# A ring of five weight slots, the last additions on VectorE, and an earlier reciprocal in a hybrid-mixer plus mixture-of-experts layer

## What was changed

The ring has five slots throughout and unit n takes slot n mod 5; a unit waits for the one five before it. The pairs run in three loops of five and one last pair. In each loop units 5, 6, 7 and 10 go out in 4, 2, 2 and 2 pieces, and `first_used` has more steps for them. The last pair scatters into the usual PSUM banks without the old sum; VectorE adds as in every pair, the squares are taken from `acc`, and GpSimd makes two of the four products with the norm's weight. The final norm's weight is spread by TensorE later in the last pair. In the front the builds are made by half, the sum and the reciprocal stand between halves; the sum of squares is made in four column groups with one more product; the pooling operand is stored in the order in which TensorE reads it, and its products come after `project(7)`.

```diff
-RING = 4
+RING = 5
...
-FRONT_UNITS = 4
+FRONT_UNITS = 5
 PAIR_UNITS = 6
-TURN = 2
-LOOPS = 7
-EXTRA = 4
...
+TURN = 5
+LOOPS = 3
+LAST = TURN * LOOPS
+ROUND_UNITS = 100
+CUTS = {5: 4, 6: 2, 7: 2, 10: 2}
+EARLY = 6
...
-        def place(n):
-            return n if n <= 4 else (n - 1) % RING
         def slot(n):
-            return at(ring, place(n) * UNIT, UNIT)
+            return at(ring, (n % RING) * UNIT, UNIT)
...
-        def credit(r, t, n):
-            return base_units(r, t) + (n + 1 if n < 4 else n if n < 9 else FRONT_UNITS + n - 3)
+        def early(r, t):
+            return r * (LOOPS * EARLY) + t * EARLY
...
-            def stream(r, t, n):
-                sync.wait_ge(s.unit_used, credit(r, t, n))
-                sync.dma_start(slot(n), source(t, n)).then_inc(landed[place(n)], 16)
+            def stream(r, t, p, last=False):
+                for u in range(PAIR_UNITS):
+                    n = PAIR_UNITS * p + u
...
+                    cuts = 1 if last else CUTS.get(n, 1)
+                    for i in range(cuts):
+                        o = slice(UNIT // cuts * i, UNIT // cuts * (i + 1))
+                        if i == cuts - 1:
+                            sync.wait_ge(s.unit_used, base_units(r, t) + n + 1)
+                        else:
+                            sync.wait_ge(s.first_used, early(r, t) + ({5: 0, 6: 3, 7: 4, 10: 5}[n] + i + 1))
...
+                            sync.dma_start(slot(n)[:, o], src[:, o]).then_inc(landed[n % RING], 16)
...
-            tt(pooled[:, :, :], pooled[:, :, :], pool_p[:, :, PADT:], ALU.subtract).then_inc(s.pooled_ready, 1)
+            tt(pooled_jc.rearrange("p k (j c) -> p k j c", j=L8), in_time(pooled), in_time(pool_p, PADT),
+               ALU.subtract).then_inc(s.pooled_ready, 1)
...
+            for n, fn, sig in ((1, tsb, s.fin_m0), (2, gsb, s.fin_m1)):
+                pool.wait_ge(s.sc_added, more * (4 * PAIRS * (ROUNDS - 1)) + (4 * PAIRS - 2 + n))
+                tt(at(xn, 512 * n, 512), at(acc, 512 * n, 512), fn, ALU.mult).then_inc(sig, 1)
...
+            A(ff_b, epsc, ACT.Sqrt)
+            act.wait_ge(s.ss_part, 1)
+            A(ss_quarter, ps[:, 6, 0:TOK], ACT.Copy, scale=1.0 / 32).then_inc(s.ss_moved, 1)
...
+            def fin_square(r, n):
+                act.wait_ge(s.sc_added, r * (4 * PAIRS) + (4 * PAIRS - 2 + n))
...
+                A(act_t[n % 2], at(acc, 512 * n, 512), ACT.Square, accum_out=ff_ss[:, n:n + 1]).then_inc(s.fin_sq, 1)
...
-            fin_square(0)
-            fin_square(1)
-            fin_sqrt(0)
-            fin_square(2)
-            fin_square(3)
-            fin_sqrt(1)
-            act.wait_ge(s.fin_m1, 1)
-            act.wait_ge(s.fin_r, 2)
-            o = at(xn, 1024, 512)
-            A(o, o, ACT.Copy, scale=ff_r[:, 1:2]).then_inc(s.fin_act, 1)
+            for i, n, sig in ((0, 1, s.fin_m0), (1, 2, s.fin_m1)):
+                act.wait_ge(sig, 1)
+                act.wait_ge(s.fin_r, i + 1)
+                o = at(xn, 512 * n, 512)
+                A(o, o, ACT.Copy, scale=ff_r[:, i:i + 1]).then_inc(s.fin_act, 1)
...
-            build_gb(0)
-            scaled_sum()
-            build_gb(1)
-            scaled_root()
-            build_gb(2)
-            build_gb(3)
+            build_gb(0, 0)
+            scaled_sum()
+            build_gb(0, 1)
+            scaled_root()
+            for n in range(1, 4):
                 for r in range(2):
+                    build_gb(n, r)
...
-                for n in () if last else range(4):
+                for n in range(4):
...
-                if k == 3 or k == 5:
+                if k == 3 or k == 4:
...
-                    for m in range(2 * k - 6, 2 * k - 2):
-                        last = mm(ps[:, 6, 0:TOK], ones, sqx[:, m, :], start=(m == 0), stop=(m == NK - 1),
-                                  skip_group_check=True)
+                    for m in range(4 * k - 12, 4 * k - 8):
+                        q = m % 4
+                        last = mm(ps[32 * q:32 * q + 32, 6, 0:TOK], ones[:, 0:32], sqx[:, m, :], start=(k == 3),
+                                  stop=(k == 4), skip_group_check=True)
...
+                if k == 5:
+                    pe.wait_ge(s.ss_moved, 1)
+                    mm(ps[:, 7, 0:TOK], ones, ss_quarter, start=True, stop=True).then_inc(s.ss_x, 1)
...
-                elif p == 0 and e == 0 and k in (0, 1, 2, 5):
+                elif p == 0 and not last_pair and (e, k) in ((0, 0), (0, 1), (0, 2), (0, 5), (1, 1)):
                     last.then_inc(s.first_used, 1)
...
+                elif p == 0 and not last_pair and e == 1 and kf == 3:
+                    last.then_inc(s.first_used, 1)
...
-                def old_sum(n):
-                    mm(ps[:, SUM_BANK[n], :], ident, at(acc, 512 * n, 512), start=True, stop=False, skip_group_check=True)
-                if last_pair:
-                    down_bias()
-                    pe.wait_ge(s.fn_ready, r + 1)
-                    for n in range(3):
-                        old_sum(n)
...
-                    if kf == 4:
-                        if last_pair:
-                            pe.wait_ge(s.gu_free, 2 * T + 4)
-                            old_sum(3)
+                    if last_pair and kf == 6:
+                        pe.wait_ge(s.gu_free, 2 * T + 4)
+                        for h in range(2):
+                            last = mm(ps[:, 4 + h, :], sel16[32 * h:32 * h + 32, :], bdn[32 * h:32 * h + 32, :],
+                                      start=True, stop=True)
+                        last.then_inc(s.fn_full, 1)
+                    if kf == (6 if last_pair else 4):
                         turn_act(T, 1)
...
-                    mm(ps[:, (SUM_BANK if last_pair else SC_BANK)[n], :], scat_t[:, i * P:(i + 1) * P],
-                       ysb[:, 512 * h:512 * h + 512], start=not last_pair, stop=True,
-                       skip_group_check=True).then_inc(s.sc_full, 1)
+                    mm(ps[:, SC_BANK[n], :], scat_t[:, i * P:(i + 1) * P], ysb[:, 512 * h:512 * h + 512],
+                       start=True, stop=True).then_inc(s.sc_full, 1)
```

More of the change, by code:

```diff
@@ L244, in sem @@
             return ctx.enter_context(nc.semaphore(name))
-        ring = sb("ring", (RING + 1) * UNIT)
+        ring = sb("ring", RING * UNIT)
         acc = sb("acc", NT * D)
@@ L326, in build_program @@
         conv_z = r3(at(ring, 25600, 544), 2)
-        pooled, cgs, bgs = (r3(at(ring, 26624 + 512 * i, 512), 2) for i in range(3))
+        pooled, cgs, bgs, pooled_jc = (r3(at(ring, 26624 + 512 * i, 512), 2) for i in range(4))
+        ss_quarter = at(ring, 20480, TOK)
         n_small, n_keep = [0], [0]
@@ L373, in build_program @@
         s = Signals(sem)
-        landed = [sem(f"landed{i}") for i in range(RING + 1)]
+        landed = [sem(f"landed{i}") for i in range(RING)]
         loaded = [sem(f"loaded{i}") for i in range(FRONT_LOADS)]
@@ L469, in early_units @@
[L469 to L474, removed]
-                    else:
[L476 to L490, removed]
-                with sync.Fori(0, LOOPS) as t:
[L492 to L512, removed]
+            def stream(r, t, p, last=False):
+                for u in range(PAIR_UNITS):
+                    n = PAIR_UNITS * p + u
+                    if u < 4:
+                        src = w_gu[bass.ds(t * (4 * TURN) + (4 * p + u), 1), :, :]
+                    else:
+                        src = w_dn[bass.ds(t * (2 * TURN) + (2 * p + u - 4), 1), :, :]
+                    src = src.rearrange("e p f -> p (e f)")
+                    cuts = 1 if last else CUTS.get(n, 1)
[5 more added lines that the diff above has]
+                            sync.wait_ge(s.first_used, early(r, t) + ({5: 0, 6: 3, 7: 4, 10: 5}[n] + i + 1))
+                        if p == 0 and not last:
+                            if u == 0:
+                                sync.wait_ge(s.front_used, 3)
+                            elif u == 1:
+                                sync.wait_ge(s.yt_full, 2)
+                            elif u == 2:
+                                sync.wait_ge(s.xo_full, 8)
+                            elif u == 3:
+                                sync.wait_ge(s.front_used, 6)
+                            elif u == 4:
+                                sync.wait_ge(s.front_used, 7)
+                        if last and u in PIECES:
+                            w = UNIT // (4 if u == 3 else 8)
+                            for j, (k0, k1) in enumerate(PIECES[u]):
+                                sync.dma_start(slot(n)[:, w * k0:w * k1], src[:, w * k0:w * k1]).then_inc(
+                                    last_piece(u, j) or landed[n % RING], 16)
+                        else:
+                            sync.dma_start(slot(n)[:, o], src[:, o]).then_inc(landed[n % RING], 16)
@@ L513, in _, with all_pairs @@
+            def all_pairs(r):
+                with sync.Fori(0, LOOPS) as t:
+                    for p in range(TURN):
```

(134 more changed lines are left out.)

79 lines of the change are left out of this document (28 added, 51 removed).

## The computation

```python
x = x + mixed @ w_out[l]
x = x + moe_ffn(rmsnorm(x, norm_ffn[l]), router_w[l], router_b[l], w_gate_up[l], b_gate_up[l], w_down[l], b_down[l])
...
return rmsnorm(x, final_norm)

def expert_block(args):          # inside moe_ffn
    xb, e = args
    gu = xb @ w_gu[e] + b_gu[e]                       # 1024 -> 2048
    gate = jnp.minimum(gu[:, :D_EXPERT], SWIGLU_LIMIT)
    up = jnp.clip(gu[:, D_EXPERT:], -SWIGLU_LIMIT, SWIGLU_LIMIT)
    act = gate * jax.nn.sigmoid(SWIGLU_ALPHA * gate) * (up + 1.0)
    return act @ w_dn[e] + b_dn[e]                    # 1024 -> 1024
```

## The kernel as it stood

| what | value |
|---|---|
| time, median of 3 runs | 1048.54 us (1048.35 to 1049.82) |
| time of the profiled execution / its span | 1050.09 us / 1048.3 us |
| mean granted TensorE clock | 0.987 |
| TensorE busy | 985.5 us (94%) |
| VectorE / ScalarE busy | 273.7 us (26%) / 120.8 us (12%) |
| HBM read | 418.70 MB |
| chain that ended last | PE 64%, DMA 30%, DVE 4% |
| first expert product / last down product ends | 131.25 us / 1037.41 us |
| weight stream ends | between 1030 and 1032 us |
| last scatter product ends, last scaled output ends | 1041.9 us, 1044.4 us |

### One profiled run, no edit

One profiled execution on the slowest core, in us unless ns is written; L12 is line 12 of the kernel. 1 busy time (PEld: TensorE's weight loads), 2 busy tenths in 40 slices (PEclk: granted clock), 3 DMA queues, 4 the chain that ended last, 5 costly groups with the idle time before them and its releaser, 6 DMA issues.

```text
span 1048.3 us, 12955 instructions
## 1 busy us (share of the span) xinstructions
PE 985.5 (94%) x5484; PEld 408.9 (39%) x5484; DVE 273.7 (26%) x587; ACT 120.8 (12%) x211; POOL 47.2 (4%) x36
## 2 busy tenths in 40 slices
PE   8999999999999989899999999999999999898997
PEld 6876534343334333242424333332424243332432
DVE  6884413122222221221312222112213122112212
ACT  3334300000000000100000000000000000001002
POOL 1960000000000000000000000000000000000000
PEclk9999999999999999999999999999999999999999
DMA  9539887999999999999999999999999999999994
GB/s 346 210 129 435 344 359 322 380 438 422 437 433 429 436 425 438 429 431 435 426 438 426 435 434 428 438 424 438 429 433 435 426 438 429 431 434 428 438 414 178
DMA packets 22524, 421.33 MB, mean 402 GB/s; under 512 B 2592, under 2 KB 2720, under 8 KB 8672
## 3 DMA queue, kind: packets, MB, share of 16 engines
q1 hardware_dynamic: 20912, 417.60, 93.5%
q10 hardware_dynamic: 1280, 1.77, 0.6%
q0 software_dynamic: 304, 1.57, 0.4%
HBM read 418.70 MB, written 1.05 MB: 400 GB/s over the span
## 4 chain that ended last, share of the span: by engine, by line
PE 64%; DMA 30%; DVE 4%; ACT 1%; issue 1%; SPq 0%; DVEq 0%; ACTq 0%
PE ps L1529 22%; PE ps L1510 22%; DMA ring<-w_gu 17%; DMA ring<-w_dn 13%; PE ps L1495 6%; PE ps L1614 3%; PE ps L1276 2%; PE ps L1264 2%; PE ps L1523 1%; PE ps L1571 1%; PE ps L1544 1%; DMA xn<-x_t 1%; DVE arena L1143 1%; PE ps L1409 1%; PE ps L1301 0%
## 5 line engine op out<-in xcount | busy, mean ns | idle before, releaser
L1510 PE MATMUL ps<-ring,arena 128*64 128x512 f32 x2048 | 460.2, 605 | 25.8 <-DMA ring<-w_gu 25.7
L1510 PEld LDWEIGHTS ps<-ring,arena 128*64 128x64 f32 x2048 | 145.2, 139 | 319.6 <-issue 287.0
L1529 PE MATMUL ps<-ring,arena 128*64 128x512 f32 x1024 | 230.0, 596 | 8.3 <-DMA ring<-w_dn 8.3
L1146 DVE TENSOR_SCALAR arena<-ps 128x512 f32<-128x512 f32 x32 | 22.1, 691 | 463.7 <-PE ps L1510 463.7
L1529 PEld LDWEIGHTS ps<-ring,arena 128*64 128x64 f32 x1024 | 70.6, 137 | 144.3 <-issue 134.2
L1614 PE MATMUL ps<-arena 128*128 128x512 f32 x128 | 59.1, 605 | 13.8 <-DVE arena L1143 13.8
L1143 DVE COPY arena<-ps 64x512 f32<-64x512 f32 x32 | 22.2, 694 | 190.3 <-PE ps L1529 190.3
L1495 PEld LDWEIGHTS ps<-arena,xn 128*128 128x128 f32 x512 | 58.4, 192 | 13.4 <-issue 13.4
L1495 PE MATMUL ps<-arena,xn 128*128 128x128 f32 x512 | 61.4, 278 | 0.9 <-DVE arena L1175 0.9
L1164 DVE TENSOR_TENSOR acc<-ps,acc 128x512 f32<-128x512 f32 x60 | 41.5, 692 | 26.8 <-PE ps L1614 26.8
L1614 PEld LDWEIGHTS ps<-arena 128*128 128x128 f32 x128 | 23.0, 189 | 50.8 <-issue 47.5
(11 more groups left out here) (255 smaller groups left out, 447.6 us busy)
## 6 DMA issues: line engine op xcount, KB each, us to landing
ring<-w_gu SPq DMA_DIRECT2D x62, 4096.0 KB, 29.8
ring<-w_dn SPq DMA_DIRECT2D x29, 4096.0 KB, 26.8
ring<-w_dn SPq DMA_DIRECT2D x9, 1024.0 KB, 22.8
ring<-w_in SPq DMA_DIRECT2D x5, 1024.0 KB, 16.2
ring<-w_out SPq DMA_DIRECT2D x4, 1024.0 KB, 17.7
ring<-w_gu SPq DMA_DIRECT2D x2, 2048.0 KB, 11.4
ring<-w_gu SPq DMA_DIRECT2D x4, 1024.0 KB, 25.6
ring<-w_dn SPq DMA_DIRECT2D x1, 2048.0 KB, 22.3
```

Of the source, the lines that this page charges most:

```text
L1146: TS(gsb, ps[:, 2 + 2 * i, :], LIMIT, None, ALU.min).then_inc(s.g_ready, 1)
L1510: last = mm(ps[64 * h:64 * h + 64, 2 + 2 * e + b, :], xtg[:, k, 64 * e:64 * e + 64], r3(slot(n), 4)[:, k % 4, FE * b + 512 * h:FE * b + 51 ...
L1529: last = mm(ps[64 * h:64 * h + 64, (Y_LAST if last_pair else Y_BANK)[e], :], act_t[e][:, (kf % 4) * P + (kf // 4) * 64:(kf % 4) * P + (kf ...
```

## Timing with the edit

Run time went down by 0.63%.

| | before | after |
|---|---|---|
| time, median of 4 runs | 1049.18 us (1048.35 to 1050.04) | 1042.76 us (1042.24 to 1043.30) |
| ratio of the times, 95% interval | | 0.9937 (0.9925 to 0.9950) |
| profiled execution / its span | 1050.09 / 1048.3 us | 1042.68 / 1040.5 us |
| TensorE busy, granted clock | 985.5 us, 0.987 | 972.3 us, 0.992 |
| first expert product | 131.25 us | 127.45 us |

The kernel is 6.4 us faster. The sum of the forecast was 14.5 us, its likeliest time 1035.5 us.

What follows compares the result with a forecast made beforehand. The prediction took the expert weight stream to bound the kernel, so its idle time counts. Terms: -9.5 - 2 - 3.8 + 0.8 = -14.5 us; with some perhaps held by other waits, 1035.5 us, 8 in 10 between 1031 and 1041.

Steps and rivals of the forecast that it cites:

- The stream of expert weights sets the pace: Expert loop: DMA share 1.00 at 432 GB/s, 58.2 us of stream per pair against TensorE's 54.0; only idle stream counts.
- the 9.5 us: Start of the experts, 160 to 200 us: a fifth slot regains idle stream; 9.8 us lost there, 9.5 taken as gain.
- Later the queue is full either way, so nothing more comes from the ring.: Expert stream after its start: the five-slot ring was to bring no further gain, as the queue is full either way.
- The strongest way to be wrong: Expert loop: four queued units and ten pieces per loop slow the stream 2.6%, costing 23 us, 1057 us; slower 0.04.
- The front: Before the experts: earlier reciprocal removes TensorE's 1.9 us wait; with cheaper sum of squares and unstrided pooling operand, 2 us gained.
- The end: Last pair: dropping identity products saves 2.77 + 1.06 us; VectorE's add and one more ScalarE copy cost 0.8 us.
- The stream was said to end 6.7 us before TensorE: End of the kernel: TensorE runs its last 34 us without a wait, the weight stream ending 6.7 us before it.

## Afterwards

### Why the prediction was wrong: the stream regained its idle time and lost most of it to code loads

The measured gain is 6.4 us (1049.18 to 1042.76, ratio 0.9937, 0.9925 to 0.9950), where 14.5 was summed and 1035.5 us forecast, with 1031 us as the lower and 1041 us as the upper bound. The direction was right, the size wrong. Point by point:

**The stream of expert weights sets the pace, and its idle time lies between 160 and 200 us.** Right. With the ring at five slots throughout, the rate there went from 310 and 342 GB/s to 440 and 422, so the 9.5 us were regained: at 200 us the stream stood 13 us ahead, 3.8 of it from the earlier start of the experts.

**"Later the queue is full either way, so nothing more comes from the ring."** This is the step that failed: it put the ring's effect on the rest of the stream at nothing. The queue was full and yet the stream lost about 6 us between 200 us and its end, because five slots need a loop of five pairs (six units a pair have to come out even with the slots), and a body that long is not kept by TensorE. Its code came in again in 16 KB blocks, 29 between 288 and 1000 us where the two-pair loop had one. In bytes that is nothing: 0.48 MB, about 1.1 us at 430 GB/s. But a block goes through one DMA engine and takes 1.0 to 1.1 us of it; eight engines get them in turn, and after every eighth block the slowest was another 1.5 us behind, half as much again as the block's own 1.0 to 1.1 us; why it is more stays open. A load is complete only when the slowest of sixteen is done. The gap between the first and the last landing of a load grew from 2.2 to 8.3 us, where it had stayed at 2.2 before. The last load's first landing came 12.5 us earlier than before, its last only 6.3. Code loads for TensorE's longer loop body are the main cause of the missing gain, and that was shown both ways: the kernel before with its two-pair loop merely written out took 1053.15 us instead of 1049.06, with a gap of 6.5 us; and the kernel after with so few products that its five-pair body stayed loaded took 1035.66 us with a gap of 2.1 us, and 1042.12 us with a gap of 7.8 once small products had made the body long again. Which DMA engines take the blocks was read from the steps of the gap and from the half-busy end of the stream (a DMA share of 0.49 between 1020 and 1024 us), not from a record of the engines.

The Trainium skill, "DMA: Bandwidth & Descriptors", section "Why a DMA increments its semaphore by 16 and not by 1", says that the engines of a DMA finish independently and each adds its own one after its data. The traces agree: sixteen landings a load, up to 8.5 us apart. The Trainium skill, "Runtime: NRT & Kernel Launch", section "Instruction fetch mechanics", gives TensorE room for 2048 instructions, filled in blocks of 16 KB, and calls the cost of crossing a block mostly hidden. The blocks are there; by the records of a pair (266 products and as many weight loads in the full kernel) the two-pair body has some 1,060 of them and the five-pair body with few products 980, and both stayed loaded; five pairs with half of the products have 1,700, the kernel after has 2,660, and both were loaded anew. Waits and register instructions are not in these counts; the trace with half of the products has 332 of them in the whole kernel. So the limit lies between 1,060 and 1,700 such records here, and 1,700 was already too long though it is below 2,048. Within a body the cost was hidden from TensorE, as the Trainium skill says (a pair took it 54.0 us up to 342 us, as before the change; only at the two jumps back it stood still, for 3.7 and 3.1 us), but not from a stream that fills all DMA engines: 4.1 us for 25 more blocks in the kernel before.

**The strongest way to be wrong was named as more queued loads and more pieces at a lower rate.** A lower rate came, 430 GB/s instead of 432 between 400 and 550 us, in the main from another cause. With the pieces of the second and third turn and both jumps back taken away, the kernel after took 1043.3 us, no less than its 1042.76. In its trace the stretch from the start of the experts to the last down product was 1.7 us shorter, 0.7 of it by a smaller gap, and ScalarE waited 2.4 us longer ahead of its last copies; so by that trace pieces and turns are worth about a microsecond. The jumps stop TensorE for 3.7 and 3.1 us, but it is quicker than the stream, and its waits for weights are 8.1 us shorter than without them (30.0 instead of 38.1).

**The front was put at 2 us.** Right in size: with the old front put back the kernel took 1044.5 us, 1.7 us more. The two traces alone would have said 3.8 us (experts start at 130.2 and 126.4), but 1.0 us of that was the landing of the input, and about 1.3 us a fall of the clock in that one execution of before (with the old front put back and no such fall the experts started at 127.7 us, 2.5 us earlier, of which the input's landing explains 1.2). That leaves 1.5 us for the new front.

**The end was put at -3.8 + 0.8 us.** Too large. From the first product on the 93rd unit of 96 to the end of the last down product TensorE took 33.8 us before (1003.60 to 1037.41) and 31.4 after (996.52 to 1027.94): 2.4 us less, not 3.8, mostly since the products that spread the final weight (1.06 us) moved into this stretch. From there to the end of the span it took 10.9 us before and 12.6 after: 0.9 us for the adds and the second ScalarE copy, as forecast, and another 0.8 us for the output stores. (In another execution with the old end, that of the kernel before with its loop written out, this last stretch took 11.8 us, so up to 0.9 us of it is scatter.) Together -0.7 us where -3.0 was forecast; this term was read from the two traces and not tried by itself. The stream was said to end 6.7 us before TensorE; its last landing came 4.9 us before the end of the last down product (1032.5 and 1037.4), and 1.8 us in the kernel after.

The sum as the traces have it, to the end of the span: start of the experts -3.8, idle stream -9.5, code loads +6.1, end -0.7, so -7.9 us against a span of 1048.3 - 1040.5 = 7.8 us shorter. The medians moved 6.4 us, as the profiled execution of before was one of its slower ones; with the 1.7 us that the front was worth by itself in place of 3.8, the sum is -5.8 us.

### What to carry to other kernels

When a kernel's weight stream keeps all DMA engines busy, a loop body that TensorE cannot keep is a cost of the stream: look at the instruction queue's packets in a steady stretch, for each change that unrolls further. Ask what else a ring size forces (here five slots forced five pairs a turn), and whether TensorE's body then still stays loaded. Where the sum goes by the difference between two traces, take the part ahead of the first changed instruction out of it.

### What the runs showed of the hardware that was not expected

- A steady DMA share of 1.00 on both sides hid a loss of 6 us: the share is a mean over sixteen engines, and what counts is the slowest. The engines did not fall back into step in 600 us, in which there were always further loads in the queue (40.5 us from a load's issue to its landing, with one landing every 9.7 us).
- Dropping the upper half of every gate, up and down product (1,536 matmul records fewer) left TensorE's busy time at 973.8 us, against 972.3 us: the two halves, which write different halves of PSUM's partitions, overlap.
- After a jump back TensorE's clock fell as well. After the first one the granted clock between 400 and 420 us was 0.86, and the first 64 products took 15.58 us instead of 13.95.
